# Three low-part subtractions moved from VectorE to GpSimd, and a table load moved ahead, in a key-selecting attention on one Trainium2 core

## Chip, cores and metric

The kernel runs on one core of one Trainium2 chip. The metric is device time in microseconds, the median of several runs. PE is TensorE, DVE is VectorE, ACT is ScalarE, POOL is GpSimd, SP is SyncE, which here only starts transfers.

## What is computed

Two blocks of two layers each, on 256 tokens of width 1024 with 16 more in front (the first block), all in 32-bit floats. The change lies in the second layer of the second block, an attention that picks keys:

```python
proj = h @ w_in                                  # c_q, c_kv (256 each), k_idx (64), w_idx (8)
rel = relu(einsum('qhd,sd->qhs', qi, k_idx))     # 8 index heads
score = einsum('qh,qhs->qs', wi, rel)            # causal
idx = top_k(score, 64)
logits = (q_lat . c_sel) * scale + bias          # 16 heads, over the picked keys
p = softmax(logits);  o = p @ v
x = x + o.reshape(S, H * Dh) @ w_o
```

The softmax is over the picked keys alone; the kernel computes all 256 and adds a large negative number to the rest.

## The kernel before, in words

Every linear layer is a sequence of weight pieces of 128 x 1024 numbers (in some layers 1408). SP loads a piece into one of four slots of `raw`. ACT rounds it to the type that TensorE multiplies fast, into `w_hi` (`act_round`, L261), DVE subtracts that from the original into `w_lo` (`dve_rest`, L270), and PE makes three products per 128 x 128 block (L314 to L316): high by high, high by low, low by high. The activations are split in the same way. Counting semaphores carry the pieces in order: `hi_ready` and `lo_ready` count pieces through the whole kernel, `piece_used` says that PE is done with a slot. SP starts the load of a piece when the low part of the piece four before it is made. ACT and DVE work three pieces ahead of PE.

Each engine has its own program, written out by hand, and runs it in order. The stage of the change, `dsa_*`, goes on each engine as follows.

ACT (`act_dsa`, L2303): rounds the pieces of the input projection, takes two small square roots for the norms of c_q and c_kv (`deviations`, L2308), starts four transfers of the bias, then rounds, copies queries and keys out of PSUM, and makes the eight relus of the index heads (L2330). It rounds the first three pieces of the output projection as well, all three before the pair loop. Then it copies the values (L2367) and enters the pair loop: for each pair of heads four exponentials with their sums (`pair_exps`, L1684), two copies of turned probabilities for the pair before (`pair_copies`, L1691), and the rounding of the output of the pair before that (`pair_high`, L1696). A function whose table isn't loaded costs a table load, which the compiler puts in front of the instruction.

DVE (`dve_dsa`, L2212): norms, the weighted sum of the relus (L2268), then the choice of 64 keys in eight rounds of maximum and replace (L2282, L2285), from which `pick` is made (L2288). Then the pair loop of eleven steps: the maxima of pair p from PSUM with the bias added (`pair_reduce`, L1638, into `sm_d`), the reciprocals and the four scalings of pair p - 1 (`pair_norm`, L1651 and L1666, in place in `sm_d`), in steps 2, 3 and 4 the low part of one piece of the output projection, and the low part of the output of pair p - 3 (`pair_low`, L1672):

```python
for p in range(HEADS // 2 + 3):
    if p < HEADS // 2:
        pair_reduce(dve, dsa, p)
    if 1 <= p <= HEADS // 2:
        pair_norm(dve, dsa, p - 1)
    if p in (2, 3, 4):
        dve_rest(dve, v.piece0 + p)
    if p > 2:
        pair_low(dve, dsa, p - 3)
```

`v.piece0 + 2` to `+ 4` are the first three pieces of the output projection, `dsa_out`.

PE (`pe_dsa`, L2385): two pairs of scores (L1597) and their masks (L2467, L2469) ahead, then for each pair p the scores and masks of pair p + 2, the turning of the probabilities of pair p (`pair_turn`, L1610) and the product with the values of pair p - 1 (`pair_values`, L1620). With pairs 6 and 7 and after the last it starts the first three tiles of the output projection (first five of eight chunks), then finishes them in the next stage.

POOL (`pool_dsa`, L2379): four squares of c_q and c_kv at the start of the stage, and nothing more until the sums of squares behind the output projection (`pool_resid`, L466).

The output projection's own step on DVE is `dve_resid` (L428): for each of eight tiles the residual add from PSUM (L438), the low part of the piece three further on, and the low part of the next layer's input (L390).

Of the kernel before, what the change touches and what calls it, by code (L numbers as in the profile page):

```python
# [7 lines left out]
F32 = mybir.dt.float32  # L8
F32R = mybir.dt.float32r
ALU = mybir.AluOpType  # L10
ACT = mybir.ActivationFunctionType
# [35 lines left out]
RING = 4  # L47
BANKS = 4
AHEAD = 3
# [38 lines left out]
def plan():  # L88
    out, piece, tile = {}, 0, 0
    for name, tiles, chunks, per_tile, per_piece in LINEARS:  # L90
        out[name] = Linear(name, tiles, chunks, per_tile, per_piece, piece, tile)
        piece += out[name].pieces
        tile += tiles
    return out, piece


LIN, NPIECES = plan()
WIDTHS = [lin.width for lin in LIN.values() for _ in range(lin.pieces)]
# [3 lines left out]
def build(nc, x_t, weights, params_d, consts_d, rel_scratch, out_t):  # L102
    ctx = ExitStack()
    with ctx:
        sems = {}

        def S(name):
            if name not in sems:
                sems[name] = ctx.enter_context(nc.semaphore(name))
            return sems[name]  # L110
# [14 lines left out]
        def sb(name, shape, dt=F32):  # L125
            at = top[0]
            t, top[0] = place(at, name, shape, dt)
            where[t.name] = at
            return t

        raw = sb("raw", [P, RING, SLOT])
        w_hi = sb("w_hi", [P, RING, SLOT], F32R)
        w_lo = sb("w_lo", [P, RING, SLOT], F32R)
# [11 lines left out]
        eps = sb("eps", [P, 2])  # L145
# [5 lines left out]
        small = sb("small", [P, 64])  # L151
# [35 lines left out]
        hi_ready = S("hi_ready")  # L187
        lo_ready = S("lo_ready")
# [34 lines left out]
        def cols(name, t=0):  # L223

            if name == "swa_out" or (name == "up1" and t % 2 == 0):
                return META - LAG, SEQ + LAG
            return (META, SEQ) if name in SECOND or name in ("up1", "down1") else (0, T)
# [14 lines left out]
        def at_piece(g, i=0, step=0):  # L242

            assert step % RING == 0
            return g % RING, g // RING + 1 + i * (step // RING)
# [18 lines left out]
        def dve_rest(dve, g, i=0, step=RING):  # L264

            if g >= END_PIECE:
                return
            slot, _ = at_piece(g, i, step)
            dve.wait_ge(hi_ready, g + 1 + i * step)
            nc.vector.tensor_tensor(w_lo[:, slot, 0:WIDTHS[g]], raw[:, slot, 0:WIDTHS[g]],  # L270
                                    w_hi[:, slot, 0:WIDTHS[g]].bitcast(F32),
                                    ALU.subtract).then_inc(lo_ready, 1)
# [155 lines left out]
        def dve_resid(dve, name):  # L428
            lin = LIN[name]
            nxt = RESID[name]  # L430
            a, n = cols(name)
            for t in range(lin.tiles):
                short = lin.per_tile == 1
                if not short:
                    for q in range(lin.per_tile):
                        dve_rest(dve, lin.piece0 + t * lin.per_tile + q + AHEAD)
                wait_tile(dve, lin, t)
                nc.vector.tensor_tensor(h[:, t, a:a + n], tile_bank(lin, t)[:, 0:n], h[:, t, a:a + n],  # L438
                                        ALU.add).then_inc(evac_done, 1)
                if short and t < lin.tiles - 1:  # L440
                    dve_rest(dve, lin.piece0 + t + AHEAD)
                if t and nxt != "final":
                    dve_x_lo(dve, nxt, t - 1)
            if nxt != "final":
                dve_x_lo(dve, nxt, lin.tiles - 1)
            if lin.per_tile == 1:
                dve_rest(dve, lin.piece0 + lin.tiles - 1 + AHEAD)
# [1246 lines left out]
        def pair_high(act, at, p):  # L1694
            at.wait(act, "o", p + 1)
            nc.scalar.activation(y_hi[:, p, META:T], at.out(p)[:, 0:SEQ], ACT.Copy).then_inc(y_hi_ready, 1)  # L1696
# [515 lines left out]
        def dve_dsa(dve, name):  # L2212
            lin, q, k, v = LIN[name], LIN["dsa_q"], LIN["dsa_k"], LIN["dsa_v"]
# [79 lines left out]
            for p in range(HEADS // 2 + 3):  # L2293
                if p < HEADS // 2:
                    pair_reduce(dve, dsa, p)
                if 1 <= p <= HEADS // 2:
                    pair_norm(dve, dsa, p - 1)
                if p in (2, 3, 4):
                    dve_rest(dve, v.piece0 + p)
                if p > 2:  # L2300
                    pair_low(dve, dsa, p - 3)

        def act_dsa(act, name):  # L2303
            lin, q, k, v = LIN[name], LIN["dsa_q"], LIN["dsa_k"], LIN["dsa_v"]

            def deviations(g):
                act.wait_ge(S("c_sum"), g + 1)
                nc.scalar.activation(c_std[:, 2 * g:2 * g + 2], bank[6][:, 384 + 2 * g:386 + 2 * g], ACT.Sqrt,  # L2308
                                     bias=eps[:, 0:1], scale=1.0 / (2 * P)).then_inc(S("c_std_ready"), 1)

            def high(g):
                for f in (2 * g, 2 * g + 1):
                    act.wait_ge(S("c_ready"), f + 1)
                    nc.scalar.activation(y_hi[:, f, META:T], ds_[:, f, :], ACT.Copy).then_inc(y_hi_ready, 1)

            def keep(lin, t, dst, scale=1.0):
                wait_tile(act, lin, t)
                nc.scalar.activation(dst, tile_bank(lin, t)[:, 0:SEQ], ACT.Copy,
                                     scale=scale).then_inc(evac_done, 1)

            def queries(*tiles):
                for t in tiles:
                    keep(q, t, qq[:, t - 4, :], HD ** -0.5)

            def relus(*heads):
                for hd in heads:
                    act.wait_ge(S("idx_done"), hd + 1)
                    if hd >= 4:
                        act.wait_ge(S("score_done"), 2 * hd - 6)
                    nc.scalar.activation(rl[:, hd % 4, :], bank[5 + hd % 3][:, 0:3 * P],  # L2330
                                         ACT.Relu).then_inc(S("relu_done"), 1)

            for t in range(6):
                act_round(act, lin.piece0 + t + AHEAD)
                if t == 0:
                    act_std(act, name)
                if t == 3:
                    deviations(0)
                if t == 4:
                    high(0)  # L2340
            deviations(1)
            for part in range(4):
                load_bias(act, bias_d, part * HEADS // 4, HEADS // 4, part_loaded[part])
            act_round(act, k.piece0)
            act_round(act, k.piece0 + 1)
            act.wait_ge(evac_done, q.tile0 + 4)
            queries(4)
            relus(0, 1)
            high(1)
            queries(5)  # L2350
            relus(2, 3)
            queries(6)
            relus(4, 5)
            queries(7)
            relus(6, 7)
            queries(8, 9)
            act_round(act, v.piece0)
            queries(10, 11)
            act_round(act, v.piece0 + 1)
            for t in range(8):  # L2360
                keep(k, t, kk[:, t, :])
                if t % 4 == 3:
                    act_round(act, v.piece0 + 2 + t // 4)
            act_round(act, v.piece0 + 4)
            act.wait_ge(piece_used, v.piece0 + 2)
            for b in range(4):
                ins = nc.scalar.activation(vrow_d[:, b // 2, 512 * (b % 2):512 * (b % 2 + 1)], bank[4 + b][:],  # L2367
                                           ACT.Copy)
                if b % 2:
                    ins.then_inc(evac_done, 1)  # L2370
            for p in range(HEADS // 2 + 2):
                if p < HEADS // 2:
                    pair_exps(act, dsa, p)
                if 1 <= p <= HEADS // 2:
                    pair_copies(act, dsa, p - 1)
                if p > 1:
                    pair_high(act, dsa, p - 2)

        def pool_dsa(pool, name):  # L2379
            lin = LIN[name]  # L2380
            for f in range(4):
                pool.wait_ge(evac_done, lin.tile0 + f + 1)
                nc.gpsimd.tensor_tensor(sqd[:, f, :], ds_[:, f, :], ds_[:, f, :],
                                        ALU.mult).then_inc(S("sqd_ready"), 1)
        def pe_dsa(pe, name):  # L2385
            lin, q, k, v = LIN[name], LIN["dsa_q"], LIN["dsa_k"], LIN["dsa_v"]

# [59 lines left out]
            for c in range(2):  # L2447
                g = v.piece0 + c
                slot = g % RING
# [359 lines left out]
```

## Time and profile before

| | |
|---|---|
| runs | 1264.12 us median of 3 (1262.39 to 1265.3) |
| profiled execution | span 1260.5 us from the first to the last instruction; the profile gives no other time of it |
| granted clock of TensorE, mean | 0.996 |
| busy: PE, DVE, ACT, POOL | 98%, 70%, 54%, 14% of the span |
| chain that ended last | PE 90%, DVE 6%, ACT 2% |
| pair loop of the changed stage | 1019.6 to 1043.6 us |

The busy share of PE is an average over many stages, nearly all of them bound by PE. The stage of the change holds one of the few stretches where PE has gaps. In a timeline a row gives start, duration, engine, line, operation, what it writes and reads, its shape and, in brackets, how long the engine stood idle before it and which instruction released it. A row with "x4" is four instructions in sequence, and its duration runs from the first's start to the last's end. Times are from the start of the span.

### The profile page before, as it was taken

The page shows a single profiled execution, that of the slowest core. Times are in us where ns is not written, and L with a number is a line of the kernel's source. Part 1 is how long each engine was busy: PE and PEld are TensorE (multiplying, and loading weights), DVE is VectorE, ACT ScalarE, POOL GpSimd, SP SyncE. Part 2 cuts the span into 40 slices and gives each one's busy share as a digit, 9 for nine tenths or more (in the row PEclk, how much of TensorE's full clock was granted, in tenths as well). Part 3 has the DMA queues.
Part 4 walks back from the last instruction along what each step waited for, and adds up shares of the span by engine and source line. Part 5 has one row for each costly group of instructions (what it writes and reads, how often), then busy time and mean ns, then how long its engine had stood idle before and what let it go on. Part 6 is the DMA issues. An engine that isn't in the chain of part 4 may idle for free.

```text
span 1260.5 us, 27678 instructions
## 1 busy us (share of the span) xinstructions
PE 1232.7 (98%) x10504; PEld 1198.0 (95%) x10504; DVE 877.4 (70%) x1614; ACT 674.4 (54%) x1212; POOL 181.8 (14%) x203
## 2 busy tenths in 40 slices
PE   7999999999999989999999999999999999999997
PEld 7889999999999879999999999999999979999997
DVE  7687578777555969888756667876455797776443
ACT  7766345555434656555545555655444586655432
POOL 0343150000113324000021004100011105000100
PEclk9999999999999999999999999999999999999999
DMA  7323257665643326655653444655555623655652
GB/s 289 100 86 105 87 158 223 206 192 193 202 152 122 101 87 206 190 184 188 218 175 126 148 151 132 203 184 185 184 185 181 201 85 117 196 187 173 196 184 68
DMA packets 60599, 206.42 MB, mean 164 GB/s; under 512 B 6112, under 2 KB 14560, under 8 KB 60384
## 3 DMA queue, kind: packets, MB, share of 16 engines
q1 hardware_dynamic: 56192, 200.85, 49.7%
q10 hardware_dynamic: 4320, 4.35, 1.1%
q8 instruction: 61, 1.00, 0.3%
q14 instruction: 26, 0.21, 0.1%
HBM read 200.99 MB, written 4.19 MB: 163 GB/s over the span
## 4 chain that ended last, share of the span: by engine, by line
PE 90%; DVE 6%; ACT 2%; issue 1%; DMA 1%; POOL 0%; DVEq 0%; SPq 0%; ACTq 0%
PE bank L314 27%; PE bank L316 27%; PE bank L315 27%; DVE cb L681 1%; DVE w_lo L270 1%; PE bank L1620 1%; PE bank L1597 1%; PE bank L1610 1%; DMA raw<-w_mix_in 1%; ACT w_hi L261 0%; ACT sm_d L1684 0%; DVE sm_d L1638 0%; PE bank L1933 0%; PE bank L1272 0%; PE bank L1266 0%
## 5 line engine op out<-in xcount | busy, mean ns | idle before, releaser
L270 DVE TENSOR_TENSOR w_lo<-raw,w_hi 128x1024 fp32r<-128x1024 f32 (+1 forms) x358 | 457.7, 1280 | 194.4 <-ACT w_hi L261 193.3
L261 ACT ACTIVATE w_hi<-raw 128x1024 fp32r<-128x1024 f32 (+1 forms) x358 | 387.6, 1085 | 287.4 <-PE bank L316 281.4
L314 PE MATMUL bank<-x_hi,w_hi 128*128 128x256 f32 (+2 forms) x1784 | 513.8, 288 | 8.4 <-DVE x_lo L390 7.7
L316 PE MATMUL bank<-x_hi,w_lo 128*128 128x256 f32 (+2 forms) x1784 | 507.8, 285 | 0.0
L315 PE MATMUL bank<-x_lo,w_hi 128*128 128x256 f32 (+2 forms) x1784 | 507.6, 285 | 0.0
L314 PEld LDWEIGHTS bank<-x_hi,w_hi 128*128 128x128 f32 x1784 | 337.4, 189 | 10.7 <-DVE w_lo L270 7.7
L316 PEld LDWEIGHTS bank<-x_hi,w_lo 128*128 128x128 f32 x1784 | 337.5, 189 | 0.0
L315 PEld LDWEIGHTS bank<-x_lo,w_hi 128*128 128x128 f32 x1784 | 336.7, 189 | 0.4
L314 PE MATMUL bank<-m_hi,w_hi 128*128 128x256 f32 x512 | 144.1, 281 | 0.0
L315 PE MATMUL bank<-m_lo,w_hi 128*128 128x256 f32 x512 | 144.1, 281 | 0.0
L316 PE MATMUL bank<-m_hi,w_lo 128*128 128x256 f32 x512 | 144.1, 281 | 0.0
L404 POOL TENSOR_TENSOR acc<-h 128x272 f32<-128x272 f32 x8 | 8.8, 1098 | 663.8 <-DVE h L438 663.8
L314 PE MATMUL bank<-a_hi,w_hi 128*128 128x272 f32 (+1 forms) x352 | 100.1, 284 | 0.0
L316 PE MATMUL bank<-a_hi,w_lo 128*128 128x272 f32 (+1 forms) x352 | 99.9, 284 | 0.0
L315 PE MATMUL bank<-a_lo,w_hi 128*128 128x272 f32 (+1 forms) x352 | 99.8, 284 | 0.0
L316 PEld LDWEIGHTS bank<-m_hi,w_lo 128*128 128x128 f32 x512 | 96.4, 188 | 0.0
L315 PEld LDWEIGHTS bank<-m_lo,w_hi 128*128 128x128 f32 x512 | 96.4, 188 | 0.0
L314 PEld LDWEIGHTS bank<-m_hi,w_hi 128*128 128x128 f32 x512 | 96.4, 188 | 0.0
L406 POOL TENSOR_TENSOR sq<-h 128x272 f32<-128x272 f32 x55 | 58.9, 1072 | 227.3 <-DVE h L438 225.8
L385 ACT ACTIVATE x_hi<-h,prm 128x272 fp32r<-128x272 f32 x64 | 32.7, 522 | 103.0 <-DVE h L438 103.0
L314 PE MATMUL bank<-y_hi,w_hi 128*128 128x256 f32 (+2 forms) x296 | 86.1, 291 | 1.5 <-DVE w_lo L270 1.0
L315 PE MATMUL bank<-y_lo,w_hi 128*128 128x256 f32 (+2 forms) x296 | 84.3, 285 | 0.0
(328 smaller groups left out, 1697.1 us busy)
## 6 DMA issues: line engine op xcount, KB each, us to landing
raw<-w_up SPq DMA_DIRECT2D x88, 512.0 KB, 4.3
raw<-w_mlp_up SPq DMA_DIRECT2D x64, 512.0 KB, 4.3
raw<-w_mlp_down SPq DMA_DIRECT2D x64, 512.0 KB, 3.5
raw<-w_down SPq DMA_DIRECT2D x32, 704.0 KB, 4.1
raw<-w_mix_in SPq DMA_DIRECT2D x29, 512.0 KB, 4.1
raw<-w_moba_in SPq DMA_DIRECT2D x24, 512.0 KB, 4.2
raw<-w_swa_in SPq DMA_DIRECT2D x12, 512.0 KB, 3.3
raw<-w_mix_out SPq DMA_DIRECT2D x8, 512.0 KB, 3.3
```

What stands on the lines that cost most here:

```text
L261: nc.scalar.activation(w_hi[:, slot, 0:WIDTHS[g]], raw[:, slot, 0:WIDTHS[g]], ACT.Copy).then_inc(hi_ready, 1)
L270: nc.vector.tensor_tensor(w_lo[:, slot, 0:WIDTHS[g]], raw[:, slot, 0:WIDTHS[g]], w_hi[:, slot, 0:WIDTHS[g]].bitcast(F32), ALU.subtract).th ...
L314: nc.tensor.matmul(out, whi, xh, start=(chunk == 0), stop=False)
L315: nc.tensor.matmul(out, whi, xl, start=False, stop=False)
L316: mm = nc.tensor.matmul(out, wlo, xh, start=False, stop=end)
L385: nc.scalar.activation(x_hi[:, c, :], h[:, c, :], ACT.Copy, scale=norm_w(name, c)).then_inc(x_hi_ready, 1)
L404: ins = nc.gpsimd.tensor_tensor(acc[:], h[:, c, :], h[:, c, :], ALU.mult)
L406: pool_link(pool, nc.gpsimd.tensor_tensor(sq[:], h[:, c, :], h[:, c, :], ALU.mult))
L681: nc.vector.scalar_tensor_tensor(out=cb[:, u % 2, :], in0=g[:, tap:tap + T], scalar=dn_w(tap, u), in1=cb[:, u % 2, :], op0=ALU.mult, op1=A ...
L1597: mm = nc.tensor.matmul(at.score_bank(2 * p + j)[:, c0:c0 + w], at.q(p, r, g), at.k(p, r, g), start=g == 1 or not at.masked, stop=not at.m ...
L1610: tr = nc.tensor.transpose(TURN_BANKS[j][:, dst:dst + P], at.slot(u)[:, c:c + P], ident)
L1620: mm = nc.tensor.matmul(at.out(p)[r, q0:q0 + w], at.v(p, j, chunk), at.pt[:, p % 2, j, src:src + w], start=(chunk == 0), stop=(chunk == 1 ...
```

## The change

The low parts of the first three pieces of the output projection leave DVE's pair loop and stand at the end of POOL's program for this stage. POOL first waits until all earlier low parts are made, which keeps `lo_ready` in order, and until `pick` is made. DVE in turn waits, before it makes the fourth low part, until POOL's three are counted. On ACT a one-column exponential of a constant into an unused column of `small` stands behind the second square root, ahead of the relus.

```diff
@@ dve_resid
                 nc.vector.tensor_tensor(h[:, t, a:a + n], tile_bank(lin, t)[:, 0:n], h[:, t, a:a + n],
                                         ALU.add).then_inc(evac_done, 1)
+                if name == "dsa_out" and t == 0:
+                    dve.wait_ge(lo_ready, lin.piece0 + AHEAD)
                 if short and t < lin.tiles - 1:
                     dve_rest(dve, lin.piece0 + t + AHEAD)
@@ dve_dsa
                 if 1 <= p <= HEADS // 2:
                     pair_norm(dve, dsa, p - 1)
-                if p in (2, 3, 4):
-                    dve_rest(dve, v.piece0 + p)
                 if p > 2:
                     pair_low(dve, dsa, p - 3)
@@ act_dsa
             deviations(1)
+            nc.scalar.activation(small[:, 48:49], eps[:, 0:1], ACT.Exp)
             for part in range(4):
                 load_bias(act, bias_d, part * HEADS // 4, HEADS // 4, part_loaded[part])
@@ pool_dsa
+            pool.wait_ge(lo_ready, LIN["dsa_out"].piece0)
+            pool.wait_ge(S("pick_ready"), 1)
+            for k in range(AHEAD):
+                g = LIN["dsa_out"].piece0 + k
+                slot = g % RING
+                pool.wait_ge(hi_ready, g + 1)
+                nc.gpsimd.tensor_tensor(w_lo[:, slot, 0:WIDTHS[g]], raw[:, slot, 0:WIDTHS[g]],
+                                        w_hi[:, slot, 0:WIDTHS[g]].bitcast(F32),
+                                        ALU.subtract).then_inc(lo_ready, 1)
```

## Rows read from the trace of the kernel before

**Rows 1.** Busy time by stretch: length, PE, PEld, DVE, ACT, POOL, clock, DMA share, GB/s
```profile
1019.60:1043.60 24.00, 20.50 (x166) 14.85 (x166) 21.74 (x107) 22.59 (x83) 0.00 (x0) 1.00 0.20 67
1043.60:1052.90 9.30, 9.30 (x80) 8.37 (x79) 2.40 (x9) 3.65 (x9) 0.00 (x0) 1.00 0.01 2
```
**Rows 2.** Timeline of PE in the pair loop: turns of the first and seventh pair
```profile
1023.68 1.01 PE L1610 MATMUL bank<-cst,sm_d 128*128 128x128 f32 x6 [1.26 <-DVE sm_d L1666]
...
1041.86 1.01 PE L1610 MATMUL bank<-cst,sm_d 128*128 128x128 f32 x6 [0.41 <-DVE sm_d L1666]
```
**Rows 3.** Timeline of ACT in the pair loop: first exponential of pairs 1, 3, 7, 8
```profile
1019.60 1.28 ACT L1684 ACT_TABLE_LOAD   x1
1020.90 0.51 ACT L1684 ACTIVATE sm_d<-sm_d,st_d 128x256 f32<-128x256 f32 x1
...
1025.16 0.50 ACT L1684 ACTIVATE sm_d<-sm_d,st_d 128x256 f32<-128x256 f32 x1
...
1038.85 0.50 ACT L1684 ACTIVATE sm_d<-sm_d,st_d 128x256 f32<-128x256 f32 x1
...
1041.78 0.50 ACT L1684 ACTIVATE sm_d<-sm_d,st_d 128x256 f32<-128x256 f32 x1
```
**Rows 4.** Timeline of DVE around the start of the pair loop
```profile
1018.51 0.36 DVE L2288 TENSOR_SCALAR pick<-score 128x384 fp32r<-128x384 f32 x1
1019.54 0.42 DVE L1638 CUSTOM_DVE_ANT_0 sm_d<-bank,bias_d 128x256 f32<-128x256 f32 x1 [0.67 <-PE bank L2469]
...
1022.86 0.18 DVE L1651 RECIPROCAL st_d<-st_d 128x4 f32<-128x4 f32 x1 [1.01 <-ACT sm_d L1684]
1023.07 1.01 DVE L1666 TENSOR_SCALAR sm_d<-sm_d,st_d 128x256 f32<-128x256 f32 x4
...
1026.24 1.22 DVE L270 TENSOR_TENSOR w_lo<-raw,w_hi 128x1024 fp32r<-128x1024 f32 x1
```
**Rows 5.** Timelines of ACT, DVE and PE where the table load goes
```profile
991.40 0.25 ACT L2308 ACTIVATE small<-bank,eps 128x2 f32<-128x2 f32 x1
...
992.91 1.06 ACT L261 ACTIVATE w_hi<-raw 128x1024 fp32r<-128x1024 f32 x1 [1.27 <-PE bank L316]
...
995.15 1.41 DVE L2252 COPY qq<-bank 128x256 f32<-128x256 f32 x4
...
997.14 0.92 PE L2412 MATMUL bank<-ds__133,qq 64*128 64x256 f32 x8
```
**Rows 6.** POOL operations of two operands: a timeline row; a line's min/median/max ns
```profile
51.76 2.55 POOL L1208 TENSOR_TENSOR bt<-a_t,cst 128x512 f32<-128x512 f32 x2 [11.68 <-DVE a_t L721]
...
L407 POOL TENSOR_TENSOR acc<-acc,sq x35: 769/776/862, 337.6 to 974.0; 128x272 f32<-128x272 f32 x35
```
**Rows 7.** POOL and DVE side by side: timeline rows; lines' min/median/max ns
```profile
104.69 3.54 POOL L1241 TENSOR_TENSOR expb<-qkv,expb 128x1088 f32<-128x1088 f32 x1
L704 DVE SCALAR_TENSOR_TENSOR cb<-gb,prm,cb x2: 502/1640/2779, 105.7 to 108.6; 128x272 f32<-128x272 f32 x2
...
427.37 0.63 POOL L1880 TENSOR_TENSOR sqr<-qs 128x272 f32<-128x272 f32 x1
427.43 0.61 DVE L1634 COPY sm_s<-prm 128x2 f32<-128x2 f32 x1
...
74.73 4.21 POOL L1208 TENSOR_TENSOR bt<-a_t,cst 128x512 f32<-128x512 f32 x3
75.83 3.47 DVE L681 SCALAR_TENSOR_TENSOR cb<-gb,prm,cb 128x272 f32<-128x272 f32 x3
```
**Rows 8.** Lines of the pair loop's maxima and scalings: min/median/max ns
```profile
L1638 DVE CUSTOM_DVE_ANT_0 sm_d<-bank,bias_d x32: 283/350/425, 1019.5 to 1040.8; 128x256 f32<-128x256 f32 x16, 128x128 f32<-128x128 f32 x16
L1666 DVE TENSOR_SCALAR sm_d<-sm_d,st_d x32: 279/314/354, 1023.1 to 1044.7; 128x256 f32<-128x256 f32 x16, 128x128 f32<-128x128 f32 x16
```
**Rows 9.** Busy time by stretch, columns as in Rows 1, where the clock fell
```profile
457.00:461.00 4.00, 1.75 (x18) 1.66 (x19) 3.56 (x19) 2.52 (x12) 0.00 (x0) 1.00 0.58 134
460.00:468.00 8.00, 8.00 (x54) 7.44 (x55) 1.39 (x5) 2.76 (x6) 0.00 (x0) 0.79 0.69 244
```

## The prediction

> **What bounds the kernel now.** I read the stage table first. The pair loop of the key-selecting attention takes 24.0 us, from 1019.6 to 1043.6; in it PE is busy 20.50, DVE 21.74 and ACT 22.59, so no engine alone is the limit, while in the 9.3 us behind it PE is busy without a break [rows 1]. A microsecond won or lost in the loop is therefore passed on one for one by the PE-bound rest; what counts is when PE gets its turn of the seventh pair, for which it waited last [rows 2].
>
> Inside the loop I read ACT. The table load fills 1019.60 to 1020.88 and the first exponential starts at 1020.90, although its maximum was written at 1019.54 + 0.42 = 1019.96 [rows 3, 4]. Then the distance from one pair's first exponential to the next is the loop's period. The last one, with no low part of a weight between, is 1041.78 - 1038.85 = 2.93 us. From the third pair (1025.16) to the eighth (1041.78) there are five periods in 16.62 us, against 5 x 2.93 = 14.65 [rows 3]. The 1.97 us more are what DVE's three subtractions (1.22 us each, at 1026.24, 1029.62 and 1033.33; the first has its row [rows 4]) cost the path: 3.66 us of work, of which over half already lay under ACT's.
>
> **The change, part by part.**
>
> *The exponential table.* The load (1.28 us) goes to behind the second square root, at 991.65, with a one-column exponential behind it; the nearest row for that is the two-column root, 0.25 us. ACT's next instruction there, a rounding, starts at 992.91 after 1.27 us of waiting [rows 5]. So 1.28 + 0.25 - 1.27 = 0.26 us late. The rounding feeds DVE's low part, behind which stand four copies that PE needs for its score products: the copies end at 995.15 + 1.41 = 996.56, PE comes to them at 997.14 [rows 5], so 0.58 us hide the 0.26. Were that cover gone, 0.26 would be the cost. The four bias loads behind it on ACT's queue are wanted only at the pair loop, 27 us on. The gain at 1019.60 is at most 1020.90 - 1020.0 = 0.9 us, not 1.28, since the first exponential then waits for its maximum; at least it is nothing, if the relu between needs a table of its own.
>
> Row against rule: the exponential follows its load by 0.02 us [rows 3]. The Trainium skill ("ScalarE: Activation LUTs", What ACT_TABLE_LOAD costs) gives a switch about 1.38 us of drain besides. By that rule the moved load would make the rounding 1.64 us late, 1.06 past its cover, and the sum below would be 2.0 us instead of 0.9; by the row there is no such drain, and I take the row.
>
> *DVE's three subtractions leave.* By the periods, 1.97 us of gain; at most 3.66, if ACT's share did not stand in their place, at least nothing.
>
> *POOL's three subtractions.* None of 1024 columns stands in the trace. Two of 512 take 2.55, so 1.275 each, and the sums of 272 take 0.776 [rows 6]: 2.08 ns a column, so 1.275 + 512 x 2.08 ns = 2.34 us. The upper bound is the 1088-column product, 3.54 us [rows 7], of which 1024/1088 is 3.33. I take 2.34, because DVE held that product up. POOL waits for the pick (1018.51 + 0.36 = 1018.87 [rows 4]); with 0.1 us of handover its pieces stand at 1018.97 to 1021.31, 1021.31 to 1023.65, and then the third. PE wants the first at 1043.6: the 17 us to spare hide the work itself.
>
> *What POOL does to DVE meanwhile.* This decides. A DVE operation with two operands in SBUF normally takes 0.50 us; begun under the 3.54 us product it took 2.78 and ended with it. A DVE copy of no more than two columns began at 427.43 under a POOL square (427.37, 0.63) and took 0.61 [rows 7]. So neither shares: the later one waits for the other's end. Three such DVE operations behind three POOL ones took 3.47 in all: at each handover one DVE operation ran, then POOL's next [rows 7]. Which of the pair loop's operations are hit? The maxima read PSUM and one SBUF operand and take 0.28 to 0.42 for 128 and 256 columns, 1.05 ns a column; the scalings that normalise take 0.28 to 0.35, 0.56 ns a column, so they read two columns at a time, SBUF to SBUF, like the copy [rows 8]. I take them as blocked and the maxima as free. The bounds are no block and a block for the whole of what is left of POOL's operation. No row shows this very scaling behind a long POOL operation; the Trainium skill ("SBUF — State Buffer", Who interferes with whom) says that a tensor_scalar in its two-port mode and a GpSimd operation exclude each other for the whole instruction, which is the second of these bounds.
>
> Step by step: the first scaling, before at 1023.07 [rows 4], would be ready 0.9 earlier, at 1022.17. POOL's second piece holds it to 1023.65. One scaling (0.25) runs, POOL's third goes in from 1023.9 to 1026.24, and the other three scalings (0.25 each) end at 1027.0, where before they ended at 1023.07 + 1.01 = 1024.08. So pair 0 is 2.9 us late, and all behind it on DVE's in-order queue (maxima of the third pair) and on PE (its turn, before at 1023.68 after 1.26 us of waiting [rows 2]). The table's 0.9 vanishes in this: POOL's end sets the time, whenever the exponentials began. From then on the five periods give back 1.97. **Sum: + 2.9 - 1.97 = + 0.9 us.**
>
> *Free edits.* DVE's new wait behind the first residual add is for a count that POOL reached 27 us before; only if POOL were late would the next low part and seven adds queue behind it. SP's loads into the three raw slots are let go 6 to 8 us earlier; ACT rounds them only with the output tiles, behind the loop, so nothing gains, and with DMA at 0.20 in the loop [rows 1] nothing collides.
>
> The profiled execution spans 1260.5 us, 3.6 under the median of the runs, 1264.12 (the profile gives no more of its own time). The sum is a difference in that execution, so I set it on the median: 1264.12 + 0.9 = **1265.0 us**.
>
> **The rivals.** About 0.2%, 2.5 us, is what a measurement of this kernel can tell from no change: faster is under 1261.6, slower over 1266.6.
>
> A, *POOL does not hold the scalings*. Then both gains stand: 0.9 + 1.97 = 2.9, so 1261.2. For it: the blocked copy has a different operation, and the scalings are short. Against it: their 0.56 ns a column.
>
> B, *DVE keeps the port for its four scalings in a row*, since nothing waits between them. They end at 1024.65, 0.6 late; POOL's third piece then stands in front of pair 1 until 1027.0, which costs about 0.9 more past ACT's work; less 1.97 that is -0.5: 1263.6. For it: between the three blocked operations of the trace DVE had a gap of 0.04 us, here it has none.
>
> C, *the other side: POOL holds longer*. Place and mechanism as in the forecast, but each extra microsecond of a piece counts three times, as all three end before DVE goes on. At 3.33 us a piece: 3 x 0.99 = 3.0 more, 1268.0. It decides from 2.34 + (2.5 - 0.9) / 3 = 2.87 us a piece. For it: the output type of w_lo, which no POOL operation here writes. Against it: the 3.54 is the only row so slow per column, and the DVE operation beside it shows that the port was contended then.
>
> D, *the clock*. PE would stand from 1022.0 to 1026.3. After PE was busy only 1.75 of the 4 us up to 461, the granted clock of the next 8 us was 0.79, that is 3.4 us at the lower level of 1.2 GHz instead of 2.4 [rows 9]. Such a stretch in the loop takes up to 8 x 0.21 = 1.7 us: 1266.7, or 1268.4 with two. Against it: 1.26 us of waiting at the same place left it whole.
>
> E, *the change doesn't do what it says*: the relus drop the table, and it is loaded again at 1019.60. For it: no row has a relu under the exponential's table; against it: the relus now run under the root's without a load of their own. In the forecast POOL's end hides that; in A the 0.9 goes: 1262.1, no difference.
>
> **How the numbers follow.** Forecast 0.40; A 0.22; B 0.12; C 0.12; D 0.12, half of it past the line; E 0.02. Faster is A, 0.22; slower is C and half of D, 0.18; the same is the rest, 0.60. The range goes from just under A (1261.2) to 1267.5: above that lie C's upper end and D's second stretch, below it little.
>
> **What would show it.** Right: three POOL rows of about 2.3 us from 1018.97; in pair 0 one scaling of some 1.5 us and one of about 2.5, the rest at 0.28 to 0.35; PE's first turn near 1026.3; periods of 2.9 afterwards; no load at 1019.60 and one near 991.65. Wrong: scalings at 0.35 throughout (A), POOL rows over 2.87 (C), a granted clock below 1.00 in the loop (D), a second load (E).

## The result, and the profile after

| | before | after |
|---|---|---|
| runs | 1262.57 us median of 17 (1262.26 to 1266.03) | 1265.84 us median of 17 (1262.67 to 1267.63) |
| ratio to before | | 1.0015, 95% interval 1.0008 to 1.0022 |
| profiled execution, span | 1260.5 us | 1264.0 us |
| granted clock, profiled execution | 0.996 | 0.992 |

The ratio says 1.9 us more (1.0 to 2.8): no change by the 0.2% of the prediction, but on the slow side of it, and the median lies 0.84 over the predicted 1265.0. The two medians are 3.27 us apart because the 17 runs of before gather in two groups, nine near 1262.4 and eight from 1263.8 to 1266.0, and their median lies in the lower one.

The spans differ by 3.5 us, and 1.57 of these are there already when `pick` is made (its end is at 1018.87 before, 1020.44 after). They come from a stretch at the lower clock in the first block's windowed attention, whose code is the same in both; its row is the first of the next fence, and before the clock of these 4 us was 1.00. So all marks below are counted from the end of `pick`. From there the rest takes 241.62 us before and 243.58 after: **1.96 us more, all in the changed stage**.

Busy time by stretch of the changed kernel, columns as in [rows 1]:

```profile
449.00:453.00 4.00, 3.22 (x32) 2.15 (x32) 3.54 (x19) 2.93 (x13) 1.22 (x2) 0.78 0.02 4
1019.60:1043.60 24.00, 19.41 (x159) 15.53 (x156) 20.59 (x95) 18.90 (x71) 7.03 (x3) 0.86 0.21 67
1024.67:1031.50 6.83, 3.76 (x17) 3.03 (x18) 5.68 (x17) 3.20 (x14) 2.93 (x2) 0.50 0.63 217
1031.50:1043.60 12.10, 12.10 (x109) 9.50 (x110) 10.70 (x57) 11.06 (x42) 0.00 (x0) 1.00 0.01 3
```

Two things are new in the pair loop. POOL works 7.03 us in it, and for 6.83 us of it the granted clock is 0.50, the 1.2 GHz level; in the loop of before the clock was 1.00 [rows 1]. From 1031.50 to 1043.60 PE has no gap at all.

Timeline rows of POOL and DVE of the changed kernel at the start of the loop, then three lines with their min/median/max durations in ns (the rows with x1 and x2 are the first scaling, and the first two, by themselves):

```profile
1020.57 7.03 POOL L2392 TENSOR_TENSOR w_lo<-raw,w_hi 128x1024 fp32r<-128x1024 f32 x3 [32.02 <-DVE pick L2290]
...
1023.54 0.18 DVE L1653 RECIPROCAL st_d<-st_d 128x4 f32<-128x4 f32 x1
1023.76 1.65 DVE L1668 TENSOR_SCALAR sm_d<-sm_d,st_d 128x256 f32<-128x256 f32 x1
...
1023.76 3.93 DVE L1668 TENSOR_SCALAR sm_d<-sm_d,st_d 128x256 f32<-128x256 f32 x2
...
1023.76 4.39 DVE L1668 TENSOR_SCALAR sm_d<-sm_d,st_d 128x256 f32<-128x256 f32 x4
...
1029.38 1.01 DVE L1668 TENSOR_SCALAR sm_d<-sm_d,st_d 128x256 f32<-128x256 f32 x4
...
L2392 POOL TENSOR_TENSOR w_lo<-raw,w_hi x3: 2359/2367/2394, 1020.6 to 1025.2; 128x1024 fp32r<-128x1024 f32 x3
...
L1668 DVE TENSOR_SCALAR sm_d<-sm_d,st_d x32: 275/344/2357, 1023.8 to 1048.2; 128x256 f32<-128x256 f32 x16, 128x128 f32<-128x128 f32 x16
...
L1640 DVE CUSTOM_DVE_ANT_0 sm_d<-bank,bias_d x32: 279/350/427, 1021.1 to 1044.3; 128x256 f32<-128x256 f32 x16, 128x128 f32<-128x128 f32 x16
```

The four scalings of pair 0 take 4.39 us instead of 1.01 [rows 4]. The first has a row of 1.65 us, the second 2.357, and the last two are over 0.46 us behind it. Pair 1's four are at 1.01 again, since POOL is through at 1027.60. The maxima take 0.279 to 0.427 us, with POOL at work beside the first of them, and before 0.283 to 0.425 [rows 8]: they are not held. So **POOL holds DVE's scalings for 4.39 - 1.01 = 3.38 us**.

PE and ACT of the changed kernel; [rows 2, 3] have the same places before:

```profile
1021.58 0.51 ACT L1686 ACTIVATE sm_d<-sm_d,st_d 128x256 f32<-128x256 f32 x1 [0.43 <-DVE st_d L1640]
...
1028.68 1.13 ACT L1693 ACTIVATE pt_d<-bank 128x384 f32<-128x384 f32 x2 [3.48 <-PE bank L1612]
1029.71 0.50 ACT L1686 ACTIVATE sm_d<-sm_d,st_d 128x256 f32<-128x256 f32 x1
...
1027.74 1.54 PE L1612 MATMUL bank<-cst,sm_d 128*128 128x128 f32 x6 [3.76 <-DVE sm_d L1668]
1029.21 1.65 PE L1599 MATMUL bank<-kk,qq 64*128 64x256 f32 x8
...
1045.36 1.00 PE L1612 MATMUL bank<-cst,sm_d 128*128 128x128 f32 x6 [0.37 <-DVE sm_d L1668]
```

PE stands 3.76 us for the first turn, and its next work runs slower: the turn takes 1.54 us instead of 1.01 [rows 2], and eight score products 1.65 instead of 0.92. The first exponential waits 0.43 us for its maximum and for nothing else.

Marks of all kernels, in us behind the end of `pick`, each from the start of a row; "held" is the time by which the rows of the scalings are longer than 1.01 us a pair:

| kernel | first exp. | first turn | exp. of pair 3 | exp. of pair 8 | seventh turn | end | held | low clock in the loop |
|---|---|---|---|---|---|---|---|---|
| before | 2.03 | 4.81 | 6.29 | 22.91 | 22.99 | 241.62 | 0 | 0 |
| after | 1.14 | 7.30 | 9.27 | 24.88 | 24.92 | 243.58 | 3.38 | 6.83 |
| table only | 1.14 | 3.93 | 5.41 | 22.03 | 22.11 | 240.76 | 0 | 0 |
| POOL only | 2.03 | 7.30 | 9.26 | 25.62 | 25.67 | 244.48 | 2.48 | 6.83 |
| both, POOL early | 1.14 | 3.93 | 5.41 | 20.03 | 20.08 | 238.69 | 0 | 0 |
| after, PE kept busy | 1.15 | 7.40 | 8.83 | 23.50 | 23.55 | 242.19 | 3.46 | 0 |
| POOL early, no table move | 2.03 | 4.81 | 6.69 | 22.25 | 22.29 | 240.99 | 0 | 3.41 |
| after, twelve small pieces | 1.15 | 4.50 | 6.89 | 22.60 | 22.64 | 241.29 | 2.55 | 0 |

From the seventh turn to the end it is 218.6 to 218.8 us in every line. So the rest passes the loop's time on one for one, as the prediction had it.

### The profile page after: what moved, and what is told of

Same layout as the page of the kernel before. It is cut to its first block, busy times and chain, and to the rows that moved or that the text cites. A ratio compares the mean times of both kernels' runs of the same rounds, so it can differ in the third digit from the quotient of the medians.

```text
span 1264.0 us, 27681 instructions
## 1 busy us (share of the span) xinstructions
PE 1234.9 (98%) x10504; PEld 1200.2 (95%) x10504; DVE 877.7 (69%) x1611; ACT 674.2 (53%) x1213; POOL 188.8 (15%) x206
## 4 chain that ended last, share of the span: by engine, by line
PE 91%; DVE 5%; ACT 2%; DMA 1%; issue 1%; POOL 0%; DVEq 0%; SPq 0%; ACTq 0%
PE bank L314 27%; PE bank L316 27%; PE bank L315 27%; PE bank L1599 2%; PE bank L1622 1%; PE bank L1612 1%; DVE cb L683 1%; DVE w_lo L270 1%; DMA raw<-w_mix_in 1%; ACT w_hi L261 0%; PE bank L1935 0%; DVE sm_d L1668 0%; PE bank L1274 0%; PE bank L1268 0%; DVE rstd L376 0%
```

## The experiments

The first four kernels ran together, the last two together later; each pair of median and ratio is against runs of before from the same chip (1263.8 us median of 35, and 1263.85 of 23).

**1. The table edit alone**

```diff
 (kernel before)
             deviations(1)
+            nc.scalar.activation(small[:, 48:49], eps[:, 0:1], ACT.Exp)
```

> The kernel before with the early exponential alone; the three low parts stay on DVE. Theory: the first exponential comes 0.9 us earlier, bound by its maximum, and the PE-bound rest passes it on: ratio to before 0.9993 (-0.9 us), no table load in front of the pair loop, one load near 991.7 us. Rival (the relus drop the table): a load again at the pair loop, ratio 1.000. Rival (1.38 us of drain behind the moved load): PE's score products about 1.1 us later, ratio 1.000.

Measured: 1263.43 us median of 12, ratio 0.9992 (0.9981 to 1.0002). The interval takes in no change as well, so the trace has to decide. ACT of this kernel, at the new place and at the loop, and PE's score products and first turn:

```profile
994.91 1.28 ACT L2342 ACT_TABLE_LOAD   x1
...
996.21 0.20 ACT L2342 ACTIVATE small<-eps 128x1 f32<-128x1 f32 x1
996.32 1.05 ACT L261 ACTIVATE w_hi<-raw 128x1024 fp32r<-128x1024 f32 x1
...
1023.26 0.51 ACT L1684 ACTIVATE sm_d<-sm_d,st_d 128x256 f32<-128x256 f32 x1 [0.42 <-DVE st_d L1638]
...
1000.39 0.92 PE L2413 MATMUL bank<-ds__133,qq 64*128 64x256 f32 x8
...
1026.05 1.01 PE L1610 MATMUL bank<-cst,sm_d 128*128 128x128 f32 x6 [0.38 <-DVE sm_d L1666]
```

There is one load, no second one at the loop, so the relus between keep the table. The score products start 21.73 us ahead of the end of `pick` (1022.12), as before (1018.87 - 997.14 [rows 4, 5]), so the rival with the drain is out too. The first exponential is 0.89 us earlier, the seventh turn 0.88, the end 0.86. The period between pair 3 and pair 8 stays at 22.03 - 5.41 = 16.62, as before.

**2. The POOL edit alone**

```diff
 (kernel after)
             deviations(1)
-            nc.scalar.activation(small[:, 48:49], eps[:, 0:1], ACT.Exp)
```

> The changed kernel without the early exponential; POOL makes the three low parts. Theory: POOL's end sets the first turn, so the table is worth nothing here: the time of the changed kernel, ratio to before 1.0015, the first scaling held about 0.9 us less than its 1.65 us, the second again 2.36 us. Rival (the two edits add up): 0.9 us slower than the changed kernel, ratio 1.0022.

Measured: 1266.51 us median of 12, ratio 1.0018 (1.0008 to 1.0029), which holds both numbers. The trace says more:

```profile
1025.44 3.49 DVE L1668 TENSOR_SCALAR sm_d<-sm_d,st_d 128x256 f32<-128x256 f32 x4
...
1028.53 1.54 PE L1612 MATMUL bank<-cst,sm_d 128*128 128x128 f32 x6 [3.75 <-DVE sm_d L1668]
...
1032.49 1.50 PE L1612 MATMUL bank<-cst,sm_d 128*128 128x128 f32 x6
...
1027.15:1033.98 6.83, 5.46 (x26) 4.39 (x27) 5.52 (x26) 3.22 (x11) 1.24 (x1) 0.50 0.47 156
```

The scalings begin 0.89 us later than in the changed kernel (4.21 behind `pick` against 3.32), are held 0.90 less, and the first turn comes at 7.30 in both. Up to there the table edit is swallowed by POOL, as forecast. Behind it this kernel is 0.75 us later at the seventh turn and 0.90 at the end, which is the rival's number, but not by the rival's way. I put the 0.75 down to the clock: its low stretch, as long, starts at 5.92 instead of 4.23 us behind `pick`, and so lies over more of PE's work, 5.46 us of it instead of 3.76 (last row, columns as in [rows 1]). By that the 1.70 us more, at half speed, cost about 0.85, an estimate. The turn of the second pair, the row with 1.50 us, falls into it; in the changed kernel that turn takes 0.84. The clock was not tested by itself here, and for the other 0.15 I have no row.

**3. Both edits, but POOL works ahead of the pick**

```diff
 (kernel after)
             pool.wait_ge(lo_ready, LIN["dsa_out"].piece0)
-            pool.wait_ge(S("pick_ready"), 1)
             for k in range(AHEAD):
```

> The changed kernel without POOL's wait for the pick: POOL starts each low part when its high part is rounded, beside DVE's choice of keys. Theory: maximum and replace read one SBUF operand one column at a time and are not held; POOL is done about 1018.5 us, before the first scaling; no scaling over 0.36 us, granted clock 1.00 in the pair loop, periods of 2.9 us: 2.9 us faster than before, ratio 0.9977. Rival (POOL holds the key choice as it holds the scalings): the choice of keys, 9.5 us, grows by up to 7 us, ratio 1.003 or more.

Measured: **1260.89 us** median of 12, ratio **0.9977** (0.9968 to 0.9986): faster than the kernels before and after. POOL, the choice of keys beside it, the first scalings and the first turn of this kernel:

```profile
1010.99 2.42 POOL L2391 TENSOR_TENSOR w_lo<-raw,w_hi 128x1024 fp32r<-128x1024 f32 x1 [23.71 <-ACT w_hi L261]
1013.72 4.94 POOL L2391 TENSOR_TENSOR w_lo<-raw,w_hi 128x1024 fp32r<-128x1024 f32 x2 [0.32 <-ACT w_hi L261]
...
L2284 DVE MAX8 small<-score x16: 275/348/423, 1009.3 to 1017.8; 128x8 f32<-128x256 f32 x8, 128x8 f32<-128x128 f32 x8
...
L2287 DVE MATCH_REPLACE8 score<-small,score x16: 276/344/414, 1009.9 to 1018.5; 128x256 f32<-128x256 f32 x8, 128x128 f32<-128x128 f32 x8
...
1022.48 1.01 DVE L1668 TENSOR_SCALAR sm_d<-sm_d,st_d 128x256 f32<-128x256 f32 x4
...
1023.09 1.01 PE L1612 MATMUL bank<-cst,sm_d 128*128 128x128 f32 x6 [0.38 <-DVE sm_d L1668]
```

The same three instructions, 2.42 us each, lie beside the maxima and replacements of the choice of keys, and none of those is held: the longest take 0.423 and 0.414 us, before 0.435 and 0.427, and the choice begins 9.88 us ahead of the end of `pick` in both. The scalings are free. From the fourth pair on the period is 2.93 us; the five periods of [rows 3] take 20.03 - 5.41 = 14.62 instead of 16.62. The end is 2.93 us earlier than before, the 2.9 that rival A gave for the whole change.

**4. The change as it is, with PE kept at work**

```diff
 (kernel after, PE's pair loop)
+                if p == 0:
+                    for n in range(20):
+                        nc.tensor.matmul(bank[7][:, 0:3 * P], ident_r[:], pick[:], start=True, stop=True)
                 pair_turn(pe, dsa, p)
```

Twenty products into a PSUM bank that is overwritten later, ahead of the first turn.

> The changed kernel with 20 idle products of 384 columns (about 3.4 us) on PE in front of the first turn, into a bank that is overwritten later. Theory (forecast plus the lower clock): the granted clock stays at 1.00 in the pair loop and 1.0 to 1.7 us come back, ratio to before 1.0003; the scalings are held as before. Rival (the wait on POOL alone makes the loss): ratio 1.0015 as without them.

Measured: 1264.37 us median of 12, ratio 1.0004 (0.9994 to 1.0014); the 1.0015 of the changed kernel lies just outside, though the two intervals overlap. PE, DVE and the stretch that was at 0.50:

```profile
1023.54 3.69 PE L2496 MATMUL bank<-pick,ident_r 128*128 128x384 f32 x20
1027.55 1.00 PE L1612 MATMUL bank<-cst,sm_d 128*128 128x128 f32 x6 [0.32 <-DVE sm_d L1668]
...
1023.48 1.67 DVE L1668 TENSOR_SCALAR sm_d<-sm_d,st_d 128x256 f32<-128x256 f32 x1
...
1027.00:1031.00 4.00, 3.68 (x30) 2.62 (x30) 3.96 (x21) 2.87 (x11) 0.41 (x1) 1.00 0.62 222
```

The scalings are held as before (3.46 us in all), but the clock stays at 1.00, the turn takes 1.00 us, and the end is 0.57 us later than before instead of 1.96. The transfers run in this stretch as they do in the changed kernel (222 GB/s here, 217 there), so they are not what slowed PE. **The clock's part of the change is 1.96 - 0.57 = 1.39 us; the hold less the 2.91 us that experiment 3 won at the seventh turn is 3.46 - 2.91 = 0.55.** Both rest on one profiled execution each; as the hold is 0.08 us longer here than in the changed kernel, the clock's part may be that much larger.

**5. POOL early without the table edit**

```diff
 (kernel of experiment 3)
             deviations(1)
-            nc.scalar.activation(small[:, 48:49], eps[:, 0:1], ACT.Exp)
```

> The three subtractions on POOL ahead of the choice of keys, without the early exponential: the table is loaded at the start of the pair loop as before. Theory (the gains of the two edits add up, the table's 0.9 us and the three subtractions' 1.97): the first exponential 2.03 us behind the end of the pick, as before, no scaling over 0.36 us, all later periods 2.93 us, the end 1.97 us earlier than before measured from the pick, 239.65 us: ratio 0.9984. Rival (the gains share the same slack, so that without the subtractions on DVE the table costs nothing): end as with both edits, 238.7 us, ratio 0.9977.

Measured: 1261.76 us median of 12, ratio 0.9988 (0.9977 to 0.9998). It holds the theory's 0.9984; the rival's 0.9977 is its very edge. In the profiled execution the end came at 240.99, not 239.65, and the reason is in three rows:

```profile
1023.74 1.46 PE L1612 MATMUL bank<-cst,sm_d 128*128 128x128 f32 x6 [1.26 <-DVE sm_d L1668]
...
1023.00:1027.00 4.00, 3.26 (x15) 2.50 (x16) 3.31 (x18) 3.83 (x17) 0.00 (x0) 0.61 0.00 0
1027.00:1031.00 4.00, 4.00 (x36) 3.35 (x36) 3.14 (x17) 3.18 (x13) 0.00 (x0) 0.96 0.02 4
```

The clock fell here for some 3.4 us (4 x 0.39 + 4 x 0.04 us lost, at half speed) behind a wait of 1.26 us, as long as the one of before that left it whole [rows 2]. Once it is over, the exponentials of pairs 4 to 8 stand 2.93 to 2.94 apart. Without it the eighth would stand at 9.19 (pair 4 of before, a period of 2.90 behind pair 3, in which no subtraction costs anything yet) + 4 x 2.93 = 20.91, and it stood at 22.25: the stretch cost 1.34. 240.99 - 1.34 = 239.65, the theory's number. By this estimate the two gains add up. The rival's 238.7 is out by a bound alone: 3.41 us at half speed can take 1.71 us at most, and 240.99 - 1.71 = 239.28.

**6. The same work in twelve small pieces**

```diff
 (kernel after)
-                nc.gpsimd.tensor_tensor(w_lo[:, slot, 0:WIDTHS[g]], raw[:, slot, 0:WIDTHS[g]],
-                                        w_hi[:, slot, 0:WIDTHS[g]].bitcast(F32),
-                                        ALU.subtract).then_inc(lo_ready, 1)
+                for c in range(0, 1024, 256):
+                    sub = nc.gpsimd.tensor_tensor(w_lo[:, slot, c:c + 256], raw[:, slot, c:c + 256],
+                                                  w_hi[:, slot, c:c + 256].bitcast(F32), ALU.subtract)
+                sub.then_inc(lo_ready, 1)
```

> The changed kernel with each of POOL's three subtractions cut into four of 256 columns, in the same place behind the pick; the same numbers are computed. Theory (the later of the two engines waits for the end of the one running instruction, and at each handover one DVE instruction runs): POOL rows of about 0.6 us; no scaling over about 0.65 us, though more of them are held; the second scaling ends 4.5 to 4.9 us behind the end of the pick (changed kernel 7.25), PE's first turn 4.6 to 5.2 us behind it (changed kernel 7.30), no low clock in the loop; end 1.0 to 1.8 us earlier than before: ratio 0.9986 to 0.9992. Rival (POOL keeps DVE out until its queue of subtractions is through, whatever their size): first scalings held as long as in the changed kernel, first turn 7.3 us or later, ratio 1.0004 to 1.0020.

Measured: 1264.89 us median of 12, ratio 1.0005 (0.9995 to 1.0015). By the time the theory missed, and the number is one that the rival gave; the profiled end is 0.33 us earlier than before, where the theory had 1.0 to 1.8. By the trace the theory's mechanism stands and its arithmetic was off. POOL, DVE and PE:

```profile
1020.52 8.46 POOL L2393 TENSOR_TENSOR w_lo<-raw,w_hi 128x256 fp32r<-128x256 f32 x12 [32.02 <-DVE pick L2290]
...
1023.71 2.54 DVE L1668 TENSOR_SCALAR sm_d<-sm_d,st_d 128x256 f32<-128x256 f32 x4
...
1027.49 2.03 DVE L1668 TENSOR_SCALAR sm_d<-sm_d,st_d 128x256 f32<-128x256 f32 x4
...
1024.89 0.55 PE L1612 MATMUL bank<-cst,sm_d 128*128 128x128 f32 x3 [0.94 <-DVE sm_d L1668]
1026.31 0.55 PE L1612 MATMUL bank<-cst,sm_d 128*128 128x128 f32 x3 [0.87 <-DVE sm_d L1668]
```

The rival is out: the second scaling ends at 3.70 + 0.745 = 4.45, the first turn is at 4.50 instead of 7.30, the clock stays whole. Each scaling of pair 0 has a row of 0.45 to 0.83 us, about one small piece. What I had left out: twelve pieces take 8.46 us, 0.74 each by their rows where I had put 0.6, so POOL is still there at pair 1 and holds two of its scalings too (2.03 instead of 1.01 us). The hold is 1.53 + 1.02 = 2.55 us, and the seventh turn is 22.64 - 20.08 = 2.56 later than in experiment 3. So small pieces cut the hold from 3.38 to 2.55 us and no further, since POOL works longer in all and meets a second pair's scalings.

## Why the prediction was right, and where not

*The bound.* Right. In the table of marks the distance from the seventh turn to the end does not move.

*The table edit.* Right: 0.89 earlier at the first exponential where 0.9 was said, limited by the maximum (0.43 us of waiting), and nothing lost at the new place. There the rows of the changed kernel are:

```profile
993.23 1.28 ACT L2342 ACT_TABLE_LOAD   x1
...
994.52 0.20 ACT L2342 ACTIVATE small<-eps 128x1 f32<-128x1 f32 x1
994.63 1.04 ACT L261 ACTIVATE w_hi<-raw 128x1024 fp32r<-128x1024 f32 x1
...
996.85 1.41 DVE L2254 COPY qq<-bank 128x256 f32<-128x256 f32 x4
...
998.70 0.92 PE L2423 MATMUL bank<-ds__133,qq 64*128 64x256 f32 x8
```

The rounding starts 25.81 us ahead of the end of `pick`, before 25.96: 0.15 late instead of 0.26. PE's score products stand 21.74 ahead of it, before 21.73, so the cover held. The exponential follows the end of the load, 994.51, by 0.01 us. The drain of about 1.38 us that the Trainium skill adds to a switch ("ScalarE: Activation LUTs", What ACT_TABLE_LOAD costs) does not show at either place; the row decides, as the prediction took it. Rival E, a second load, occurred in no kernel with the early exponential.

*DVE's three subtractions.* Right: 1.97 was read from five periods; experiments 1 and 3 differ by exactly this edit, and their ends by 240.76 - 238.69 = 2.07.

*POOL's piece.* Right: 2.34 worked out, 2.37 measured, so rival C (over 2.87) fell; the output type of `w_lo`, its ground, does not show in the piece's length. A longer piece was not tried.

*Hold on the scalings.* The mechanism was right, which threw out A and B: one scaling of 1.65 us (about 1.5 said), one of 2.36 (2.5 said), one scaling through at each handover, the maxima free. The second scaling's row ends at 1023.76 + 3.93 = 1027.69, POOL's third piece at 1027.60. The rule of the Trainium skill ("SBUF — State Buffer", Who interferes with whom) is that the one who comes second is kept out for the whole instruction; the trace agrees. The size was 0.4 us too large: I let the scaling that ran at the handover push POOL's third piece back by 0.25 us and three scalings follow it. POOL's three rows add up to 7.12 us in 7.03, so nothing pushed it back, and only two whole scalings came behind. The first turn came 7.30 - 4.81 = 2.49 us later than before, where the sum had 2.9; 2.49 - 1.97 = 0.52, and experiment 4, which shows the hold without the clock, has 0.57.

*The clock.* **This is the term that was mis-sized: the sum had nothing for it.** Rival D, put at 0.12, came on top of the forecast: PE stood for 3.76 us, the clock was at 0.50 for 6.83 us, and it cost 1.39 us. That is near the 1.7 that D had for one stretch of 3.4 us; the stretch was twice as long, but PE was busy for only 3.76 us of it. It was 0.57 + 1.39 = 1.96 us in the end, not 0.9. That 1265.84 is near 1265.0 all the same is in part luck: the hold was 0.4 too large, and the three runs of before on which the sum was set had a median 1.55 us above that of the 17. On the 17 runs' median the 1.96 would have given 1264.5; the rest of the way to 1265.84 lies within the spread of the runs. The argument against D, that a wait of 1.26 us had left the clock whole, was one row of one execution; experiment 5 has the same wait and a fall behind it. Over all runs the mean granted clock was 0.9910 in the changed kernel, 0.9926 and 0.9929 in the 35 and 23 runs of before, and 0.9933 with PE kept busy. Only one execution of the changed kernel was profiled; its fastest run took 1262.67 us at a clock of 0.994, so the fall need not stand in every run.

*The free edits.* Nothing contradicts them: POOL was through at 1027.60, and the first product of the output projection on PE stands at 1047.10.

So the 2.9 us that the two edits can bring were more than taken back: 3.38 us by the hold on the scalings of pair 0, and 1.39 by the clock behind PE's wait. With the hold gone (experiment 3) both go.

## What to carry to other kernels

Before work is moved to GpSimd, look at which VectorE instructions will run beside it: here three pieces cost nothing beside the maxima and replacements of the choice of keys and 3.4 us beside scalings in SBUF, and the only difference between the two kernels is one wait. So try moved work as early as its inputs allow, and not only where it happened to stand. And when a change makes TensorE wait longer, price the clock as part of the sum, not as a side case.

## What the runs showed that I had not expected

- The loop's lateness is the hold to within some hundredths. Against experiment 3 the seventh turn is 3.47 us later in experiment 4 (hold 3.46) and 2.56 in experiment 6 (hold 2.55).
- POOL's 1024 columns take 2.37 us beside DVE's scalings, which are held, and 2.42 beside the choice of keys, which is not: the waiting is on DVE's side.
- Behind two waits of the same length, 1.26 us, the clock fell in one execution (experiment 5) and not in another (before); in the changed kernel and in experiment 2 the low stretch was as long but began 4.23 and 5.92 us behind `pick`. What else decides it stays open; no run here was made for that.
